# Moving two more of every eight expert rows from VectorE to TensorE in the sum over the second expert table

**Profile.** The page is one execution under the profiler, slowest core; times in us unless marked ns, Lnnn a source line. Parts: engine busy times, 40 slices in busy tenths (PEclk is TensorE's granted clock), DMA queues, the critical chain, the costliest instruction groups (busy, mean ns, idle before and its releaser), DMA issues.

```text
span 5643.9 us, 31416 instructions
## 1 busy us (share of the span) xinstructions
PE 2742.9 (49%) x7999; PEld 1250.4 (22%) x7999; DVE 3470.1 (61%) x6785; ACT 665.1 (12%) x1658; POOL 2578.6 (46%) x2564
## 2 busy tenths in 40 slices
PE   7756567305408615516564387901611833705327
PEld 1433333101102212203312243400200312301102
DVE  6031532598894576594624763199797577696784
ACT  1111221001001101101101131100100200101001
POOL 0000000156756647665322462045754765767776
PEclk9668558758859858858887698955965966958769
DMA  5231002288988999999586794168998999999999
GB/s 199 104 76 55 2 30 82 101 316 321 338 305 327 369 322 378 388 376 349 200 312 225 269 326 158 52 251 287 352 331 304 365 394 386 367 358 394 411 391 369
DMA packets 462313, 1543.67 MB, mean 274 GB/s; under 512 B 48604, under 2 KB 62044, under 8 KB 457772
## 3 DMA queue, kind: packets, MB, share of 16 engines
q0 software_dynamic: 368640, 1342.34, 63.1%
q1 hardware_dynamic: 93512, 199.50, 10.2%
HBM read 1529.38 MB, written 12.29 MB: 273 GB/s over the span
## 4 chain that ended last, share of the span: by engine, by line
DVE 28%; PE 25%; DMA 21%; POOL 15%; issue 8%; ACT 2%; SPq 1%; DVEq 1%; POOLq 0%; ACTq 0%
POOL arena L1764 15%; DVE arena L1807 14%; DMA arena<-in_peer_v_dram,arena 6%; DMA arena<-in_peer_u_dram,arena 6%; PE ps L1612 4%; PE ps L662 3%; PE ps L1884 3%; DMA arena<-in_ada_w_dram 3%; PE ps L772 2%; PE ps L1885 2%; PE ps L314 2%; PE ps L811 2%; DMA arena<-in_odd_w_in_dram 2%; PE ps L1185 1%; DVE arena L1563 1%
## 5 line engine op out<-in xcount | busy, mean ns | idle before, releaser
L1764 POOL DMA_INDIRECT arena<-in_peer_u_dram,arena x1280 | 1223.1, 956 | 2435.9 <-DVE arena L1730 1446.9
L1764 POOL DMA_INDIRECT arena<-in_peer_v_dram,arena x1280 | 1355.3, 1059 | 615.3 <-issue 321.7
L1807 DVE CUSTOM_DVE_ANT_0 arena<-arena,ps 128x1024 f32<-128x1024 f32 x1280 | 1503.2, 1218 | 205.6 <-DMA arena<-in_peer_u_dram,arena 114.2
L1896 DVE SCALAR_TENSOR_TENSOR arena<-arena 128x1024 f32<-128x1024 f32 x640 | 822.1, 1285 | 705.9 <-DMA arena<-in_peer_v_dram,arena 669.4
L1884 PE MATMUL ps<-arena 128*128 128x512 f32 x1280 | 726.0, 650 | 381.2 <-DMA arena<-in_peer_v_dram,arena 344.2
L1885 PE MATMUL ps<-arena 128*128 128x512 f32 x1280 | 670.6, 606 | 0.0
L1907 PE MATMUL ps<-arena 128*128 128x512 bf16 x20 | 9.0, 549 | 995.1 <-DVE arena L1807 995.1
L1877 ACT ACTIVATE arena<-arena 128x128 f32<-128x128 f32 x640 | 252.8, 401 | 1155.1 <-PE ps L1885 1153.8
L1884 PEld LDWEIGHTS ps<-arena 128*128 128x128 f32 x1280 | 203.3, 193 | 802.9 <-DMA arena<-in_peer_v_dram,arena 543.9
L1612 PE MATMUL ps<-arena 128*128 128x512 f32 (+1 forms) x1024 | 292.3, 447 | 67.9 <-DMA arena<-in_peer_w_q_dram 67.9
L1885 PEld LDWEIGHTS ps<-arena 128*128 128x128 f32 x1280 | 249.6, 195 | 318.8 <-issue 318.8
(11 more groups left out here) (231 smaller groups left out, 2717.0 us busy)
## 6 DMA issues: line engine op xcount, KB each, us to landing
arena<-in_ada_w_dram SPq DMA_DIRECT2D x24, 2048.0 KB, 9.1
arena<-in_peer_w_q_dram SPq DMA_DIRECT2D x16, 2048.0 KB, 15.4
arena<-in_peer_u_dram,arena POOLq DMA_INDIRECT x1280, 6.8
arena<-in_peer_v_dram,arena POOLq DMA_INDIRECT x1280, 6.4
arena<-in_even_w_in_dram SPq DMA_DIRECT2D x8, 2048.0 KB, 16.8
arena<-mod_rows SPq DMA_DIRECT2D x8, 1536.0 KB, 6.8
arena<-in_odd_w_in_dram SPq DMA_DIRECT2D x6, 2048.0 KB, 17.2
arena<-s_in SPq DMA_DIRECT2D x4, 2048.0 KB, 12.2
```

The lines of the kernel that those rows point to most:

```text
L1764: nc.gpsimd.indirect_dma_start(out=ring[:, j, :], out_offset=None, in_=table, in_offset=bass.IndirectOffsetOnAxis(ap=expert[:, t, n:n + 1] ...
L1807: nc.vector.tensor_tensor_reduce(ring[:, j, :], ring[:, j, :], h_banks, 1.0, 0.0, ALU.mult, ALU.add, kept).then_inc(u_used, 1)
L1896: nc.vector.scalar_tensor_tensor(acc, ring[:, j, :], wslot[:, parity, j:j + 1], acc, ALU.mult, ALU.add).then_inc(acc_used, 1)
```

**Old kernel.**

| | before |
|---|---|
| median of 3 runs | 5650.41 us (5639.48 to 5655.66) |
| time of the profiled execution | 5645.68 us |
| its span | 5643.9 us |
| mean granted TensorE clock | 0.749 of full speed |
| TensorE busy | 2742.9 us (49%) |
| VectorE busy | 3470.1 us (61%) |
| GpSimd busy | 2578.6 us (46%) |
| ScalarE busy | 665.1 us (12%) |
| diagonal products, both halves (L1884, L1885) | 726.0 + 670.6 us |
| VectorE's multiply-adds (L1896) | 640 x 1285 ns, 822.1 us |
| dot products (L1807) | 1280 x 1218 ns, 1503.2 us |
| gathers of the second table (L1764) | 1280 x 1059 ns, 1355.3 us |

**Task.**

```python
def peer(h, w_q, sub_keys, u_tab, v_tab):
    ...  # top 16 of 16 x 16 product keys for each of 8 heads -> idx, gate
    def chunk(args):
        xc, ic, gc = args
        a = jax.nn.gelu(jnp.einsum('td,thkd->thk', xc, jnp.take(u_tab, ic, axis=0), preferred_element_type=F32))
        return jnp.einsum('thk,thkd->td', (gc * a).astype(v_tab.dtype), jnp.take(v_tab, ic, axis=0))
```

**Change tried.** Slots 0, 1, 2, 4, 5 and 6 of each round go to TensorE, and 3 and 7 to VectorE, instead of the even slots to one and the odd ones to the other. There are now six buffers for diagonal matrices instead of four, and the two small areas behind them move. Semaphore counts follow the lengths of the two tuples.

```diff
-PE_ROWS = (0, 2, 4, 6)
-DVE_ROWS = (1, 3, 5, 7)
+PE_ROWS = (0, 1, 2, 4, 5, 6)
+DVE_ROWS = (3, 7)
 DIAGS = len(PE_ROWS)
...
         diag = view("PEER", 1536, DIAGS * P).rearrange("p (s n) -> p s n", s=DIAGS)
-        aslot = view("PEER", 2176, 2 * RING)
-        wslot = view("PEER", 2240, 2 * RING).rearrange("p (s n) -> p s n", s=2)
+        aslot = view("PEER", 2304, 2 * RING)
+        wslot = view("PEER", 2336, 2 * RING).rearrange("p (s n) -> p s n", s=2)
```

**Effect.** Run time went up by 1.3%.

The changed kernel takes 5714.56 us (median; 5712.14 to 5719.61) against 5648.04 us for the kernel before: 1.0129 times as long, 95% interval 1.0111 to 1.0148 (the two medians alone give 1.0118). The profiled execution took 5712.72 us, its span is 5710.9 us. Two rows of every round went away from VectorE, the engine with the larger busy share, and the time rose by 66 us.

The account below looks back on a forecast made before the run. The prediction took TensorE to bound the sums over the second table, six rows filling each 10.3 us round. Its terms, 27 + 55 - 20 = +62 us, gave 5712 us, range 5650 to 5800.

Parts of the forecast that it names:

- two more rows per round would fill TensorE: Ten sums over the second table: six rows of 1.72 us take 10.3 us, the whole round.
- VectorE's relief: First and sixth sums, with VectorE's top-16 search and GpSimd's long issues: may get 10 us each back, 20 together.
- hardly anything waited for VectorE: Sums over the second table: the change takes two rows of 1.28 us from VectorE, where hardly anything waited for it.
- TensorE's load: Ten sums over the second table: 27 us for overrun stretches and 55 us for lost slack, 82 us in the prediction.
- 27 for sums that TensorE overruns: Sums where TensorE alone needs more than the stretch: these grow by about 27 us.
- slack that it loses: Other sums: less room for late rows, half-clock starts and layer-work waits; 3 to 8 us per sum, 55 us together.
- TensorE's other work: Same stretch of each sum: taken as TensorE's busy time less 64 rows of about 1.98 us, added to 165 us.
- the prediction's count: Fifth sum: TensorE alone needs about 218 us with 96 rows, against a stretch of 210 us.
- The slow start of a sum: First rows of a sum, at half clock: two more microseconds or so per sum.

**Why the prediction was right, and which of its terms were off.**

The prediction said 5712 us, slower, because two more rows per round would fill TensorE; the time was 5714.56 us. The direction and the cause held. That the sum came within 3 us is luck: two of its terms, of opposite sign, were both too small and nearly cancelled.

**The main cause, TensorE's own time, is shown.** A row costs TensorE 1.72 us at full clock, and the change adds 320 rows. In the ten sums over the second table its busy time went from 1489 to 1914 us, and from 77% to 97% of their length. With only that load added (zero products of the same length beside an unchanged split) the kernel took 5776.58 us, 1.0222 times the kernel before: 129 us more than the 5647.36 us timed with it, and 116 us more in the sums. In the profile the turn is seen in who waits for whom: TensorE's idle time ahead of its first product of a row fell from 381 to 33 us, and GpSimd's waits for TensorE rose from 240 to 414 us.

**What VectorE's relief gives back, 20 us in the prediction: undersized, and its way misjudged.** The prediction said that hardly anything waited for VectorE and granted 10 us each in the first and sixth sums, for VectorE's other work there and for GpSimd's long gathers. With two of VectorE's four multiply-adds per round cut to 8 columns, and TensorE as before, the kernel took 5608.13 us, 0.9927 times the time before: 39 us less, and 48 us less in the sums, in seven of the ten. Hardly anything did wait for VectorE: before the change GpSimd waited 27 us in all for its multiply-adds. What they do is lengthen GpSimd's gathers, and outside the second and fifth sums it is mostly these that set the pace. These are the changes of each sum and of GpSimd's busy time in it, against the kernel before, in us, with VectorE's work shortened and with five rows on TensorE and three on VectorE:

| sum | 1 | 2 | 3 | 4 | 5 | 6 | 7 | 8 | 9 | 10 |
|---|---|---|---|---|---|---|---|---|---|---|
| VectorE shortened: sum | -9.2 | -0.2 | -7.2 | -8.0 | -3.8 | -6.1 | +2.1 | -8.8 | 0.0 | -6.9 |
| GpSimd busy | -8.0 | -4.0 | -6.7 | -7.6 | -14.0 | -5.7 | +1.9 | -8.6 | +0.3 | -7.1 |
| five and three: sum | +0.9 | +8.1 | +4.7 | -1.2 | +16.7 | -1.4 | +7.0 | +1.6 | +2.2 | -7.9 |
| GpSimd busy | +0.7 | -2.1 | +5.0 | +1.1 | -10.1 | -1.9 | +6.3 | +0.6 | +1.7 | -8.4 |

Apart from the second and the fifth, where TensorE has the most other work, each sum follows GpSimd's busy time within 2.3 us. With the change, GpSimd was busy 12 and 9 us less in the first and sixth sums, which became 14 and 11 us shorter. No run changed the gathers alone.

These are rows of GpSimd's timeline and then of VectorE's, in the first sum of the kernel before (start, duration):

```profile
1389.09 1.34 POOL L1764 DMA_INDIRECT arena<-in_peer_v_dram,arena  x1 [0.30 <-PE ps L1885]
1390.73 0.94 POOL L1764 DMA_INDIRECT arena<-in_peer_v_dram,arena  x1 [0.30 <-issue]
```

```profile
1388.33 1.28 DVE L1896 SCALAR_TENSOR_TENSOR arena<-arena 128x1024 f32<-128x1024 f32 x1 [1.60 <-DMA arena<-in_peer_v_dram,arena]
1390.90 1.28 DVE L1896 SCALAR_TENSOR_TENSOR arena<-arena 128x1024 f32<-128x1024 f32 x1 [1.28 <-DMA arena<-in_peer_v_dram,arena]
```

The gather at 1389.09 began while a multiply-add ran (until 1389.61) and took 1.34 us; the one at 1390.73 began 0.17 us ahead of one and took 0.94 us. In the whole trace of the kernel before, the 545 gathers that began inside a multiply-add took 1205 ns on average and the other 735 took 951 ns; the more of the multiply-add was left, the longer they took: 1012 ns with under 0.3 us left, 1244 ns with 0.3 to 0.6 us, 1595 ns with 0.6 to 0.9 us. Over the kernel the mean gather of the second table went from 1059 to 1011 ns with the shortened multiply-adds and to 1009 ns with the change. The Trainium skill, "SBUF — State Buffer", section "SBUF: two separate sides", says that VectorE and GpSimd share a pair of ports held as a lock for a whole instruction, and that an instruction of VectorE with two inputs in SBUF takes it against a GpSimd operation that reads SBUF. The trace agrees (1.34 against 0.94 us, and gathers that last longer the more of the multiply-add is left); that it is this lock no run here isolated.

**What TensorE's load costs, 82 us in the prediction (27 for sums that TensorE overruns, 55 for slack that it loses): undersized.** The load alone cost 116 us in the sums, 18 of them in longer gathers. Part of the gap is a misreading: the prediction took TensorE's other work as its busy time less 64 rows of 1.98 us, the length of a row that stands alone. Where other products follow at once a row takes 1.72 us and the rest is already other work. In the fifth sum, the products of the second table aside, TensorE has 83 us of work (193 less 64 x 1.72), not 53. The count for 96 rows is then 83 + 165 = 248 us, and the trace has 249 us busy in a sum of 266 us, where the prediction's count was 218 us. It had also cut the sum short, at 210 us where it takes 226. This sum alone grew by 40 us, the largest step of all: 56 us more work, of which only 16 us went into idle time (33 before, 17 after). The slow start of a sum, by contrast, cost no more than before: in the tenth sum the starts of the first four rows span 8.2 us before and 7.7 us after.

**The largest losses lie beside the layer work, not where the rows alone fill the round.** The ninth and tenth sums have nothing beside them, and six rows of 1.72 us are 10.3 us, as long as the round already was: they changed by +4 and -5 us. The second and fifth, with the other tiles' attention and projections in TensorE's one ordered stream, made +22 and +40 us. With the even split put back in these two alone, the kernel took 5665.85 us, ratio 1.0025 against the changed kernel's 1.0129, and the two gave back 20 and 42 us.

**The relief does not come in proportion to the rows moved.** With five rows on TensorE and three on VectorE the kernel took 5681.40 us, 34 us more than before (six rows: 66 us), where a rule by which TensorE costs nothing until it is full, with some relief from VectorE, had it at 5630 to 5665 us. The rule missed by its second half. Only the second and fifth sums, where TensorE's work comes closest to their length before (204 of 207 us and 219 of 226), grew by clearly more than GpSimd's gathers did. In the third TensorE's work (163 us) filled 93% of the 175 us that the sum had taken, and GpSimd waited for TensorE 7.0 us against 8.5 before; the sum grew by 4.7 us, with GpSimd's gathers taking 5.0 us more. With a quarter of VectorE's multiply-adds gone, the mean gather was 1051 ns (1059 before, 1009 with half of them gone). Which gathers meet a multiply-add depends on the order of slots too, and its part is open.

**What stays open.** Of the 67 us between the two profiled spans, 9 lie ahead of the first expert stage, in work that is the same in both, and 12 with TensorE's load alone. No run took them apart. And the cost of the load and the gain of the relief, each measured alone, add to +68 us in the sums and +90 us by the medians, where the change made +59 and +66.

**What to carry to other kernels.**

Before moving work between engines, count the time that it costs on the receiver, packed as it will run (1.72 us a row here, against 1.28 us on the giver), add the receiver's other work in the same stretch, and compare with that stretch, not with the whole span: 49% busy over the kernel was 77% in the stretches that mattered and up to 87% in some. Look also at what the giver's instructions do to a third engine: VectorE's multiply-adds were waited for only 27 us, and yet shortening half of them gave back 39 us, because they lengthen GpSimd's gathers where these set the pace. And split per stage where the stages differ: the same six rows saved 14 us where GpSimd's gathers set the pace beside a busy VectorE and cost 40 us where TensorE was full.

**What the runs showed of the hardware.**

A row's four records on TensorE sum to 2.04 us of listed durations (1.02 + 1.02), but rows start every 1.72 us when packed; records overlap, so a sum of durations overstates what one more row costs, and a row standing alone (1.98 us) does too. The Trainium skill, "Perfetto Trace Analysis", section "Identifying the Most-Contended Engine", says that busy time of matmuls is not a good measure of how close a kernel is to its roofline, because pipelined instructions look smaller in a trace. No run here measures the distance to a roofline, but busy time was a poor price of a row: 320 more rows raised the busy time in the sums by 424 us, 1.33 us a row, although each took 1.72 us. This fits rows that had stood alone (1.98 us) being packed.

Not expected: the start of the first dot product, ahead of which no instruction differs, followed the size of the program. These are the lines of part 3 for the queue of kind instruction (packets, MB) of the kernel before, the changed one and the one with TensorE's load alone, whose first dot products started at 1092.7, 1102.1 and 1104.7 us:

```profile
q8 instruction: 63, 1.03, 0.1%
```

```profile
q8 instruction: 72, 1.18, 0.1%
```

```profile
q8 instruction: 79, 1.29, 0.1%
```

The other three kernels lie in the same order (1.03, 1.10 and 1.15 MB with 1095.1, 1099.5 and 1101.8 us). Six single executions show that the two go together, not why.
